# One in eight value rows of a stretch of the expert stage weighed and added by VectorE in place of TensorE

### What is the reference?

```python
def peer_ffn(h, w_query, sub_keys, expert_u, expert_v):
    B, T, D = h.shape                       # D = 1024
    tokens = h.reshape(-1, PEER_BLOCK, D)   # blocks of 128 tokens

    def block(hb):
        q = (hb @ w_query).reshape(PEER_BLOCK, PEER_HEADS, 2, PEER_KEY_DIM // 2)
        s = jnp.einsum('thpk,hpnk->thpn', q.astype(jnp.float32), sub_keys.astype(jnp.float32))
        s_top, i_top = lax.top_k(s, PEER_TOPK)
        ...
        best, pos = lax.top_k(cand, PEER_TOPK)
        expert = jnp.take_along_axis(cand_idx, pos, axis=-1)
        g = jax.nn.softmax(best, axis=-1)
        u = expert_u[expert]
        v = expert_v[expert]
        a = jax.nn.gelu(jnp.einsum('td,thkd->thk', hb, u).astype(jnp.float32), approximate=False)
        return jnp.einsum('thk,thkd->td', (g * a).astype(hb.dtype), v)

    return lax.map(block, tokens).reshape(B, T, D)
```

### What was edited?

Of each 8 steps from 53 to 117 and from 133 to 197 one is taken out of TensorE's sum, 18 in all (9 in each of the first two tiles). ScalarE makes no diagonal for it. VectorE multiplies the v rows with their weight and adds them to a tile of its own, `added`, 13 steps after the dot of the same step; for these tiles `add_tile` adds `added` to the sum in PSUM before the gate, one operation more for each of the two tiles. `added` lies where row buffer 15 lies, so that this buffer comes into use at tick 272 and not at 46. The counts of the semaphores are turned into counts without the added steps (`summed`).

```diff
@@ -43,8 +43,9 @@
 LAT_ORDER = (2, 3, 0, 1)
 STRIPS = 4 * D // WCOLS
 ROWS = 16
-ROW_FREE_AT = (0,) * 11 + (156,) * 3 + (46,) * 2
+ROW_FREE_AT = (0,) * 11 + (156,) * 3 + (46, 272)
 V_LATER, V_LAST = 12, 8
+ADDED = tuple(range(53, 120, 8)) + tuple(range(133, 205, 8))
 IDX_BUFS, G_BUFS = 4, 3
 FIRST_AT = ((0,), (1,), (2, 3), (4, 5), (6, 7, 8, 9), (10,), (11, 12), (13, 14, 15, 16))
 CHOOSE_AT = ((0,), (1,), (2,), (3,), (4,), (5,), (6,), (7,), (8, 9), (10,), (11,), (12,), (13, 14), (15, 16))
@@ -132,6 +133,7 @@
         kT = view(arena, 21504, 2, TOK)
         gain_qk = view(arena, 22528, QKW)
         turned = view(arena, 23808, 4, HD)
+        added = view(arena, 15360, D)
         probs0 = view(arena, 24064, 2, 512)
 
 
@@ -388,6 +390,7 @@
         row_in = [sem(f"row_in{r}") for r in range(ROWS)]
         u_used = sem("u_used")
         v_used = sem("v_used")
+        v_added = sem("v_added")
         acts_made = sem("acts_made")
         wts_made = sem("wts_made")
         diag_made = sem("diag_made")
@@ -523,13 +526,17 @@
         held_by = {r: (-1, None, 0) for r in range(ROWS)}
         for i, gather in enumerate(gathers[0] + gathers[1]):
             kind, e = gather
-            tick = 10000 if i >= 500 else i if i < V_LATER else (i + V_LATER) // 2
+            tick = 10000 if i >= 600 else i if i < V_LATER else (i + V_LATER) // 2
             r = min((r for r in range(ROWS) if tick >= ROW_FREE_AT[r]), key=lambda r: (held_by[r][0], r))
             row_of[gather], row_before[gather], row_count[gather] = r, held_by[r][1], held_by[r][2] + 1
             held_by[r] = (i, gather, held_by[r][2] + 1)
 
         def wait_row(eng, kind, e):
             eng.wait_ge(row_in[row_of[kind, e]], 16 * row_count[kind, e])
+
+        def summed(n):
+
+            return n - sum(1 for e in ADDED if e < n)
 
         def wait_query(eng, s):
             ph, n = s // 16, s % 16
@@ -575,10 +582,16 @@
                         wait_h(pool, "hT2", 0, 3)
                     elif r < 14:
                         pool.wait_ge(pv_done, 48)
+                    elif r < 15:
+                        pool.wait_ge(turn_filled, QK_CHUNKS)
                     else:
-                        pool.wait_ge(turn_filled, QK_CHUNKS)
+                        pool.wait_ge(y_read, 2)
+                elif before[0] == "u":
+                    pool.wait_ge(u_used, before[1] + 1)
+                elif before[1] in ADDED:
+                    pool.wait_ge(v_added, ADDED.index(before[1]) + 1)
                 else:
-                    pool.wait_ge(u_used if before[0] == "u" else v_used, before[1] + 1)
+                    pool.wait_ge(v_used, summed(before[1] + 1))
                 pool.indirect_dma_start(rows[:, r, :], None, a["peer_u"] if kind == "u" else a["peer_v"],
                                         bass.IndirectOffsetOnAxis(ap=idx[:, s % IDX_BUFS, k:k + 1], axis=0)
                                         ).then_inc(row_in[r], 16)
@@ -613,8 +626,10 @@
                 act.wait_ge(wts_made, 2 * s + half + 1)
                 for j in js:
                     e = 16 * s + HALF * half + j
+                    if e in ADDED:
+                        continue
                     if e >= HALF:
-                        act.wait_ge(v_used, e - HALF + 1)
+                        act.wait_ge(v_used, summed(e - HALF + 1))
                     act.activation(diag[:, j, :], ident[:, :], ACT.Copy,
                                    scale=wts[:, half, j:j + 1]).then_inc(diag_made, 1)
 
@@ -792,8 +807,10 @@
 
             def sum_row(e):
 
+                if e in ADDED:
+                    return
                 wait_row(pe, "v", e)
-                pe.wait_ge(diag_made, e + 1)
+                pe.wait_ge(diag_made, summed(e + 1))
                 if e % 512 == 0:
                     pe.wait_ge(x_mixed, 8 if e else 2)
                 if e and e % 128 == 0:
@@ -1050,7 +1067,7 @@
                                              op0=ALU.mult, op1=ALU.add)
                 elif piece == 14:
                     if s >= IDX_BUFS:
-                        dve.wait_ge(v_used, 16 * (s - IDX_BUFS + 1))
+                        dve.wait_ge(v_used, summed(16 * (s - IDX_BUFS + 1)))
                     dve.tensor_scalar(idx[:, s % IDX_BUFS, :], flat, float(layer * EXPERTS), None,
                                       ALU.add).then_inc(idx_made, 1)
                 elif piece == 15:
@@ -1070,22 +1087,41 @@
                 dve.tensor_tensor_reduce(out=u, in0=u, in1=h[:, tile_of(s), :], scale=1.0, scalar=0.0, op0=ALU.mult,
                                          op1=ALU.add, accum_out=dots[:, half, j:j + 1]).then_inc(u_used, 1)
 
+            def add_row(e):
+
+                wait_row(dve, "v", e)
+                v = rows[:, row_of["v", e], :]
+                w = wts[:, e // HALF % 2, e % HALF:e % HALF + 1]
+                if e == ADDED[0]:
+                    dve.wait_ge(turn_filled, QK_CHUNKS)
+                if e == ADDED[0] or e - HALF not in ADDED:
+                    dve.tensor_scalar(added, v, w, None, ALU.mult).then_inc(v_added, 1)
+                else:
+                    dve.scalar_tensor_tensor(out=added, in0=v, scalar=w, in1=added, op0=ALU.mult,
+                                             op1=ALU.add).then_inc(v_added, 1)
+                dve.drain()
+
             def weigh(s, half):
 
                 dve.wait_ge(acts_made, 2 * s + half + 1)
                 if s:
-                    dve.wait_ge(diag_made, 16 * s + HALF * half - HALF)
+                    dve.wait_ge(diag_made, summed(16 * s + HALF * half - HALF))
                 dve.tensor_tensor(wts[:, half, :], acts[:, half, :], g[:, s % G_BUFS, half * HALF:(half + 1) * HALF],
                                   ALU.mult).then_inc(wts_made, 1)
 
             def add_tile(pos):
 
                 t = (*LAT_ORDER, 0, 1)[pos]
-                dve.wait_ge(v_used, 128 * (pos + 1))
+                dve.wait_ge(v_used, summed(128 * (pos + 1)))
                 wait_mod(dve, "gate1b" if layer else "gate5c" if t >= LAT_TILES else "gate5l")
                 y = h[:, t, :]
                 of_tile = gate[:, t // LAT_TILES if layer == 0 else 1, :]
-                dve.tensor_tensor(y, ps_o[:, :], of_tile, ALU.mult).then_inc(y_read, 1)
+                if pos < 2:
+                    dve.tensor_tensor(y, ps_o[:, :], added, ALU.add).then_inc(y_read, 1)
+                    dve.drain()
+                    dve.tensor_tensor(y, y, of_tile, ALU.mult)
+                else:
+                    dve.tensor_tensor(y, ps_o[:, :], of_tile, ALU.mult).then_inc(y_read, 1)
                 dve.drain()
                 ins = dve.tensor_tensor(x[:, t, :], x[:, t, :], y, ALU.add)
                 if layer:
@@ -1195,6 +1231,8 @@
             for s in HEADS[layer]:
                 for k in range(16):
                     dot(s, k)
+                    if 16 * s + k - 13 in ADDED:
+                        add_row(16 * s + k - 13)
                     if k == 3 and s > first:
                         weigh(s - 1, 1)
                     if k == (9 if s == HEADS[layer][-1] else 11):
```

### Where does the old version spend its time?

One profiled execution on the slowest core, in us unless ns is written; L12 is line 12 of the kernel. 1 busy time (PEld: TensorE's weight loads), 2 busy tenths in 40 slices (PEclk: granted clock), 3 DMA queues, 4 the chain that ended last, 5 costly groups with the idle time before them and its releaser, 6 DMA issues.

```text
span 2624.9 us, 24234 instructions
## 1 busy us (share of the span) xinstructions
PE 2234.8 (85%) x6987; PEld 1140.3 (43%) x6987; DVE 1639.2 (62%) x3973; ACT 657.2 (25%) x1701; POOL 1587.6 (60%) x1556
## 2 busy tenths in 40 slices
PE   6798799999998888988878987879959878877778
PEld 3577455555453434443323522344744434322223
DVE  3665866677767666566566665427476666666653
ACT  2342333344312121112113111124222121222111
POOL 0003576777777775777766777600057777767775
PEclk8899899999999998999999999989979999999999
DMA  6535799999999999999999999933389999999997
GB/s 263 208 145 232 260 409 392 373 394 393 371 402 410 410 410 400 411 410 410 410 410 377 410 409 409 400 141 132 142 304 386 410 410 410 410 410 406 406 404 317
DMA packets 240788, 932.80 MB, mean 355 GB/s; under 512 B 27407, under 2 KB 27791, under 8 KB 226575
## 3 DMA queue, kind: packets, MB, share of 16 engines
q0 software_dynamic: 222320, 810.30, 78.4%
q1 hardware_dynamic: 18336, 120.96, 11.9%
HBM read 930.07 MB, written 1.08 MB: 355 GB/s over the span
## 4 chain that ended last, share of the span: by engine, by line
PE 42%; DMA 27%; POOL 17%; issue 7%; DVE 4%; ACT 1%; DVEq 1%; SPq 1%; ACTq 0%; POOLq 0%
DMA arena<-in_peer_v,weights 22%; PE ps_o L803 21%; POOL arena L582 17%; DMA arena<-in_peer_u,weights 4%; PE w L824 3%; PE w L1610 2%; PE w L1601 1%; PE ps_s L853 1%; PE w L1622 1%; PE ps_o L1698 1%; PE w L1839 1%; PE w L1737 1%; PE w L775 1%; PE w L876 1%; DVE arena L1070 1%
## 5 line engine op out<-in xcount | busy, mean ns | idle before, releaser
L803 PE MATMUL ps_o<-arena,weights 128*128 128x512 f32 x3072 | 1503.8, 619 | 276.5 <-DMA arena<-in_peer_v,weights 225.7
L1070 DVE CUSTOM_DVE_ANT_0 arena<-arena,h 128x1024 f32<-128x1024 f32 x768 | 940.1, 1225 | 667.0 <-DMA arena<-in_peer_u,weights 656.5
L582 POOL DMA_INDIRECT arena<-in_peer_u,weights x768 | 788.3, 1026 | 592.9 <-DVE weights L1054 329.5
L803 PEld LDWEIGHTS ps_o<-arena,weights 128*128 128x128 f32 x3072 | 555.8, 194 | 1013.6 <-issue 504.5
L582 POOL DMA_INDIRECT arena<-in_peer_v,weights x768 | 792.3, 1032 | 314.1 <-issue 162.5
L618 ACT ACTIVATE weights<-ident,weights 128x128 f32<-128x128 f32 x768 | 243.4, 390 | 805.2 <-DVE weights L1078 732.5
L824 PE MATMUL w<-hT,weights 128*128 128x256 f32 (+1 forms) x768 | 173.7, 349 | 0.0
L824 PEld LDWEIGHTS w<-hT,weights 128*128 128x128 f32 x768 | 134.3, 192 | 89.9 <-issue 82.3
L610 ACT ACTIVATE weights<-weights 128x8 f32<-128x8 f32 x96 | 20.0, 209 | 571.4 <-DVE weights L1070 571.3
L1610 PE MATMUL w<-weights,hT 128*128 128x256 f32 x256 | 61.5, 403 | 13.8 <-DMA weights<-in_even_w_in 12.9
L610 ACT ACT_TABLE_LOAD x55 | 70.6, 1283 | 1.0
(11 more groups left out here) (233 smaller groups left out, 1899.4 us busy)
## 6 DMA issues: line engine op xcount, KB each, us to landing
weights<-in_peer_w_query SPq DMA_DIRECT2D x27, 1024.0 KB, 8.1
weights<-in_mod_rows_w SPq DMA_DIRECT2D x12, 1024.0 KB, 5.8
arena<-in_peer_u,weights POOLq DMA_INDIRECT x768, 11.6
arena<-in_peer_v,weights POOLq DMA_INDIRECT x768, 11.4
mod<-in_mod_strips_w SPq DMA_DIRECT2D x12, 1024.0 KB, 8.1
weights<-in_mod_last_w SPq DMA_DIRECT2D x12, 1024.0 KB, 4.9
weights<-in_even_w_in SPq DMA_DIRECT2D x11, 1024.0 KB, 6.9
weights<-in_mod_cols_w SPq DMA_DIRECT2D x8, 1024.0 KB, 13.6
```

What stands on the lines that cost most here:

```text
L582: pool.indirect_dma_start(rows[:, r, :], None, a["peer_u"] if kind == "u" else a["peer_v"], bass.IndirectOffsetOnAxis(ap=idx[:, s % IDX_BU ...
L803: mm = pe.matmul(ps_o[:, b * 512:(b + 1) * 512], diag[:, e % HALF, :], rows[:, r, b * 512:(b + 1) * 512], start=(e % 128 == 0), stop=(e % ...
L1070: dve.tensor_tensor_reduce(out=u, in0=u, in1=h[:, tile_of(s), :], scale=1.0, scalar=0.0, op0=ALU.mult, op1=ALU.add, accum_out=dots[:, half ...
```

### How long did it take before?

| What | Value |
|---|---|
| time, median of 3 runs | 2631.58 us (2631.43 to 2633.56) |
| time of the profiled execution | 2626.71 us, its span 2624.9 us |
| TensorE, matmuls | 2234.8 us busy, 85% |
| VectorE | 1639.2 us busy, 62% |
| GpSimd | 1587.6 us busy, 60% |
| ScalarE | 657.2 us busy, 25% |
| read from HBM | 930.07 MB, 355 GB/s over the span |
| chain that ended last, by engine | TensorE 42%, transfers 27%, GpSimd 17%, VectorE 4% |

### What was expected?

The prediction took TensorE to bound 450 to 650 us and full transfers, at 410 GB/s, to bound the stretch by 850 us. Its terms, 9 + 1 - 2, gave near 8 us and 2623 us, range 2613 to 2636 us.

### Faster or slower?

New time over old: 1.0055, so slower.

The changed kernel takes 2645.38 us (median; 2640.89 to 2650.17) against 2631.51 us for the kernel before in the same series: a ratio of 1.0055, 95% interval 1.004 to 1.007. It is about 14 us slower, and the prediction was 2623 us, in a range of 2613 to 2636 us.

A forecast was written before the change was run, and what follows sets the result against it.

The forecast's parts named there:

- TensorE sets the pace from 450 to 650 us, so 9 rows less of it win 9 us, and 1 us behind: Steps 53 to 117, about 430 to 620 us: nine rows free about 17 us of TensorE; 9 us won, 1 us just behind.
- VectorE has room, so its 22 us hide: Added rows on VectorE: 1.2 us each, 22 us in all, hidden since it is busy 32 to 37 us of 50.
- 12 buffers should feed the transfers: Up to tick 156, one buffer fewer leaves 12, enough because 11 moved 408 GB/s from 350 to 400 us.
- The second nine rows bring nothing: Steps 133 to 197, about 660 to 850 us: TensorE is freed mostly where transfers set the end, so nothing is won.
- The two larger tile ends cost about 2 us: Ends of the two tiles with added rows: they were put at a loss of about 2 us.
- The strongest way to the other side: 12 buffers, freed by a slower VectorE, don't cover landing time; transfers stay at 380 GB/s, 2640 us; slower by over 0.2%: 0.16.

### Why was the prediction wrong?

**The main cause.** The 18 added rows gave time back on an engine that did not set the pace, TensorE, and made the one that did, GpSimd, slower, by way of VectorE. Over the 260 transfers that GpSimd issues nearly without a wait (numbers 160 to 419, from about 500 us of the span on), the kernel before took 364.2 us and the changed one 380.1 us; what the issues took beyond 0.937 us each, their excess, rose from 40.1 to 56.5 us, and that accounts for all of it. Issues that start within one of VectorE's dots (u rows times h, summed) make up 37.8 and 54.9 us of these. With 18 adds on VectorE, the 18 rows taken from TensorE and every row buffer in place, the kernel took 2636.34 us (ratio 1.0036); with the same rows taken from TensorE and almost nothing put on VectorE it took 2629.55 us (1.0001), against 2629.32 us for the kernel before in that series. The other half is the row buffer that comes into use late, for the most part in a stall of 16.9 us at its first use: with that alone changed the kernel took 2636.82 us (1.0036).

The forecast was a sum of 9 and 1 us won and 2 us lost, with VectorE's adds and the missing buffer put at nothing. By the runs there is no gain clear of noise, the adds cost about 7 us and the buffer about 7 us.

**"TensorE sets the pace from 450 to 650 us, so 9 rows less of it win 9 us, and 1 us behind."** This is the first step that failed, and it takes away the whole gain. I read it from TensorE's busy time of 50 us in each window of 50 us, and took the 1.93 us of a row sum as time won. But a matmul's record holds time in the pipeline, and a full busy share does not say that nobody else is at the limit. The sign was in the same windows, from 500 us on: GpSimd's 39 us of 50 over 36 issues, and beside them gaps of 0.3 us that nothing ended. 36 x (1.09 + 0.305) is 50 us. Only ahead of about 480 us was the reading right: from 430 us on GpSimd waited 10.9 us for rows that TensorE had yet to use, for the last time at 479 us. The chain of waits from 500 to 860 us, which showed TensorE's row sums at 44.6% and GpSimd's issues at 9.9%, misled in the same way: it hardly showed an engine that was never idle. The Trainium skill warns of the first half in "Perfetto Trace Analysis", section "Identifying the Most-Contended Engine": the busy share of matmuls is no good measure of how near the kernel is to its limit. This case agrees, with 50 us of 50 in each window from 500 to 650 us and no gain measured: with the 18 rows left out and almost nothing put on VectorE, which tests the step by itself, the ratio was 1.0001 (0.9989 to 1.0013).

**"VectorE has room, so its 22 us hide."** This step failed too: a term put at nothing cost about 7 us. The duration was right, 1.28 us for an add against 1.2 us. VectorE did go on waiting for u rows, 95.6 us after 94.8. What was wrong is the notion that the cost of an operation is only its time on its own engine. An issue of GpSimd that starts within a dot ends 0.81 us after the dot's end, in 150 of 151 cases of the changed kernel. In these 260 issues the held ones (over 1.1 us) went from 55 to 83, in part because more dots start when VectorE gets to them and fewer when their row lands. Of the dots in the same time 50 before and 64 after started without a wait of over 0.25 us, and 30 and 45 of them held an issue for over 1.1 us; of those that had waited, 77 and 66, it was 19 and 32. The adds themselves held none: issues that started within one took 0.94 us. With a one-input sum over the row in place of each add, 1.21 us long, the issues still took 49.8 us beyond 0.937 us each, against 36.7 us with the rows left out and 54.7 us with the adds; but the ratio was only 1.0012, against 1.0036 with the adds, so VectorE's time counts without being shown to be all of it. The Trainium skill has such a hold in "SBUF — State Buffer", section "Who interferes with whom": a VectorE instruction with two inputs from SBUF contends with a GpSimd instruction that reads SBUF, and the one that starts first keeps the port. For a VectorE operation that starts first this trace agrees: the dot reads its row and h from SBUF, the gather reads its indices there, and the issue is held. So does the case of one input: in the seven traces 19 issues started up to 0.43 us into a `tensor_reduce` of 0.68 us that reads SBUF alone, and none took over 0.95 us. For an issue that starts first no blocking shows: the 619 dots that started 0.1 to 0.9 us into an issue of the changed kernel took 1.225 us on average and 1.229 us at most, and the 110 that started outside of issues 1.228 us on average.

**"12 buffers should feed the transfers."** This held roughly: with the buffer alone taken away, the same 260 issues took 367.1 us against 364.2 us, with 3.4 us of waits. But the price of the buffer, about 7 us, is the third term that was missing from the sum. I took the number of buffers to be all of their price. The first use of the late buffer waits for the second tile's end, which VectorE reaches at step 270, while GpSimd wants the buffer for step 272 with some 7 steps in hand. Since it issues in order, everything behind it waits as well: 19.2 us with the buffer alone changed and 16.9 us in the changed kernel. Given out at step 288 the same buffer brought the changed kernel to 2639.53 us (ratio 1.0042 against 1.0055, with intervals that overlap), and no gap there was over 8.8 us.

**"The second nine rows bring nothing."** No run shows that they won anything. They cost, though: of the 16.4 us that the excess grew, 11.3 us fell on the last 148 of the 260 gathers (steps 142 to 215), where the second nine are added.

**"The two larger tile ends cost about 2 us."** The operation that each of them has more took 1.23 us; what it cost the kernel no run separates.

**The strongest way to the other side**, 2640 us by slower transfers, had the right symptom, 376 to 385 GB/s, and the wrong reason. GpSimd did not wait for buffers in that stretch (0.7 us in 380.1 us); its own issues were longer.

**Whether the two causes simply add up is open.** By the medians the adds cost 7.0 us and the buffer 7.5 us by itself, and both together 13.9 us. By the ratios, 1.0036 twice, they would make 1.0072 where the change made 1.0055 (1.004 to 1.007). In the profiles, the kernel with the adds alone loses 14.3 us by gather 420 and wins 7.2 us back by gather 560, since a GpSimd that is late waits less at the tile's end. In the changed kernel the stall takes that slack: these 140 issues take 204.5 us, against 192.3 us with the adds alone and 199.5 us before. The spans of the profiled executions of before and after lie 19.6 us apart, more than the medians, so the parts read from them carry some microseconds of scatter. How the cost of an add divides between its time on VectorE and its second input stays open.

### What carries over to other kernels?

When GpSimd issues many transfers, add up its issue durations and the fixed gap between them before looking at anyone's busy share: if they fill the window, GpSimd is the bound, whatever TensorE's share says. Work moved to VectorE can then have a second price, since it can shift two-input operations ahead of the starts of issues; measure the length of an issue before and after. A buffer that becomes free late must be scheduled by when the in-order issuer reaches it, and not by when its consumer needs it.

### What did the runs show of the hardware?

An indirect transfer of 128 rows of 4 KB costs GpSimd 0.937 us and 0.305 us to the next: 1.24 us for 512 KB, or 422 GB/s, just above the 410 GB/s at which the transfers run when nothing else holds them. So I estimate that a mean issue over 0.975 us already makes GpSimd the limit (512 KB at 410 GB/s are 1.28 us, less 0.305 us). In the steady stretch the two engines fall in step by themselves: of the 1536 issues in the kernel before, about 500 start 0.2 us ahead of a dot and are not held, and about 480 start 1.0 us into one and take 1.01 us. Work on VectorE between the dots can break this step: 18 operations of 1.21 to 1.28 us brought the excess of 260 issues to 50 or 55 us, 18 operations on a single column left it at 37 us.
